# Delta-rule recurrence with the heads of a pair on the two column halves and block-diagonal steps

### What does this kernel compute?

```python
def rwkv7_scan(r, decay, k, v, kk, a):          # all (1, 256, 8, 64)
    def step(state, inp):                        # state (1, 8, 64, 64)
        r_t, w_t, k_t, v_t, kk_t, a_t = inp
        sa = jnp.einsum('bhvk,bhk->bhv', state, -kk_t)
        state = (state * w_t[:, :, None, :]
                 + sa[..., None] * (kk_t * a_t)[:, :, None, :]
                 + v_t[..., None] * k_t[:, :, None, :])
        return state, jnp.einsum('bhvk,bhk->bhv', state, r_t)
    ...
    _, y = lax.scan(step, state0, xs)
```

### Which lines change?

The two heads of a pair now lie in partitions 0 to 63 and 64 to 127 of one bank, written by matmuls on the two halves of the array's columns. GT becomes a block-diagonal 128x128 matrix per pair and chunk, so that a chunk step has 4 matmuls and not 8, and VectorE adds 128x256 elements and not 64x512. The state products come once, behind both groups. The outputs that need no state are made ahead of the steps, and the outputs of each chunk are accumulated into a bank of their own (psum[7]) right behind that chunk's step. The identity matmuls on r_e are replaced by an addition on VectorE. GpSimd makes one of the three spread operands, and clears the off-diagonal halves of GT once. The last block leaves out its last step, whose result nothing reads.

```diff
@@ in hgrn_stage, pool_part @@
+                steps_ = view(HT, HC * NCH, P)
+                G(pool.memset(steps_[0:64, :, 64:P], 0.0))
+                G(pool.memset(steps_[64:P, :, 0:64], 0.0))
+                tell(G, pool_to_pe)
@@ in rwkv_stage @@
-            GT = work.take(8, NCH, 64)
-            S = work.take(NCH + 1, 8, 64)
-            spread = work.take(2, 3, NCH, 64)
+            GT, H = view(HT, HC, NCH, P), work.take(HC, NCH, 64)
+            S = work.take(NCH + 1, HC, 64)
+            spread = work.take(2, 3, 2, NCH * 64)
-            Nt = view(2 * PANEL + 1024, 4, P)
+            Nt = view(X, 8, P)
-            P0, Pt0 = [work.take(4, P), view(X, 4, P)], [view(X + 512, 4, P), view(X + 1536, 4, P)]
+            Pt0 = [view(2 * PANEL + 2048 + 1024 * k, 8, P) for k in range(2)]
+            P0 = [work.take(8, P) for _ in range(2)]
-            R = Nt
+            R = view(X + 1536, HC, P)
+            QUADS = (range(0, 8, 2), range(1, 8, 2))
+            PAIRS = [(m, p) for m in range(HC) for p in range(2)]
@@ pe_part: the state products, once for all pairs, in place of once in each of the two groups @@
-                        for q, h in enumerate(heads):
-                            dve_to_pe.wait(pe)
...
-                            bank = act_banks.claim(pe)
-                            mm(bank[0:64, :], eye(h), flat(DI[:, h // 2])[base:base + 64, :], True, False)
-                            full(act_banks, mm(bank[0:64, :], Z[:, h, 0:64], flat(sp3[:, 0]), False, True))
-                            bank = act_banks.claim(pe)
-                            mm(bank[0:64, :], ke_tok[:, 64 * h:64 * h + 64], flat(sp3[:, 1]), True, False)
-                            full(act_banks, mm(bank[0:64, :], beta_tok[:, 64 * h:64 * h + 64], flat(sp3[:, 2]), False, True))
+                    for o in range(2):
+                        products(o)
+                        with_values(o)
                         for j in range(4):
...
+                            power_step(o, j)
+                    for m in range(HC):
+                        dve_to_pe.wait(pe)
+                        pool_to_pe.wait(pe)
+                        sp3 = spread[:, m % 2]
+                        bank = act_banks.claim(pe)
+                        mm(bank[:, :], ident, DI[:, m].rearrange("p c e -> p (c e)"), True, False)
+                        for p in range(2):
+                            ins = mm(bank[64 * p:64 * p + 64, :], Z[:, 2 * m + p, 0:64], sp3[:, 0, p, :], False, True)
+                        full(act_banks, ins)
+                        bank = act_banks.claim(pe)
+                        for k, left in ((1, ke_tok), (2, beta_tok)):
+                            for p in range(2):
+                                ins = mm(bank[64 * p:64 * p + 64, :], left[:, P * m + 64 * p:P * m + 64 * p + 64],
+                                         sp3[:, k, p, :], k == 1, k == 2)
+                        full(act_banks, ins)
@@ pe_part: outputs that need no state, ahead of the steps @@
+                    bank = dve_banks.claim(pe)
+                    for m, p in PAIRS:
+                        ins = mm(bank[64 * p:64 * p + 64, P * m:P * m + P], Z[:, 2 * m + p, 0:64], Y1[:, 2 * m + p, :], True, True)
+                    full(dve_banks, ins)
...
+                    sums = psum[7]
+                    for left, right in ((v_tok, Y2), (Z[:, :, 64:P], Y1)):
+                        for m, p in PAIRS:
+                            mm(sums[64 * p:64 * p + 64, P * m:P * m + P], left[:, 2 * m + p, :], right[:, 2 * m + p, :],
+                               m == 0 and right is Y2, False)
@@ pe_part: the steps, and the outputs of each chunk beside them @@
                     for c in range(NCH):
                         dve_banks.settled(pe)
-                        bank = dve_banks.claim(pe)
-                        for h in range(8):
-                            ins = mm(bank[0:64, 64 * h:64 * h + 64], GT[0:64, h, c, :], S[0:64, c, h, :], True, True)
-                        full(dve_banks, ins)
-                    for o in range(2):
-                        heads = range(o, 8, 2)
-                        bank = dve_banks.claim(pe)
-                        for q, h in enumerate(heads):
-                            mm(bank[0:64, P * q:P * q + P], eye(h), head(r_e, h, B), True, False)
-                            ins = mm(bank[0:64, P * q:P * q + P], Z[:, h, 0:64], Y1[:, h, :], False, True)
-                        full(dve_banks, ins)
-                        dve_banks.settled(pe)
-                        bank = dve_banks.claim(pe)
-                        for q, h in enumerate(heads):
-                            mm(bank[0:64, P * q:P * q + P], v_tok[:, h, :], Y2[:, h, :], True, False)
-                            mm(bank[0:64, P * q:P * q + P], Z[:, h, 64:P], Y1[:, h, :], False, False)
-                            for c in range(NCH):
-                                ins = mm(bank[0:64, P * q + CH * c:P * q + CH * c + CH], S[0:64, c, h, :],
-                                         R[0:64, q, CH * c:CH * c + CH], False, c == NCH - 1)
-                        full(dve_banks, ins)
-                        dve_banks.settled(pe)
+                        if c < NCH - 1 or B < NX - 1:
+                            bank = dve_banks.claim(pe)
+                            for m in range(HC):
+                                ins = mm(bank[:, 64 * m:64 * m + 64], GT[:, m, c, :], S[:, c, m, :], True, True)
+                            full(dve_banks, ins)
+                        for m, p in PAIRS:
+                            ins = mm(sums[64 * p:64 * p + 64, P * m + CH * c:P * m + CH * c + CH],
+                                     S[64 * p:64 * p + 64, c, m, :], R[64 * p:64 * p + 64, m, CH * c:CH * c + CH],
+                                     False, c == NCH - 1)
+                    ins.then_inc(recurrent_out_full.sem, 1)
+                    dve_banks.settled(pe)
@@ dve_part @@
+                    for o in range(2):
+                        masked(o)
+                        values_in(o)
+                        for j in range(4):
+                            power_in(o, j)
+                            if o == 0:
+                                steps_of(j)
+                        spread_out(o, 1)
+                    for m in range(HC):
+                        if m >= 2:
+                            dve.wait_ge(act_banks.full.sem, products0 + 2 * (HC * B + m - 1))
+                            spread_out(m, 1)
+                        spread_out(m, 2)
+                        tell(V, dve_to_pe)
...
+                    V(dve.tensor_tensor(R, quad(bk), r_e[:, :, P * B:P * B + P], ALU.add), dve_banks.freed)
+                    for c in range(NCH if B < NX - 1 else NCH - 1):
                         bk = dve_banks.take(dve)
-                        V(dve.tensor_tensor(S[0:64, c + 1], bk[0:64, :].rearrange("p (h e) -> p h e", e=64),
-                                            H[0:64, :, c, :], ALU.add), dve_banks.freed)
...
+                        V(dve.tensor_tensor(S[:, c + 1], bk[:, 0:256].rearrange("p (m e) -> p m e", e=64), H[:, :, c, :],
+                                            ALU.add), dve_banks.freed)
+                    recurrent_out_full.wait(dve)
+                    V(dve.tensor_copy(obT[:, :, P * B:P * B + P], psum[7][:, :].rearrange("p (m t) -> p m t", m=HC)))
+                    tell(V, recurrent_out_taken)
@@ act_part @@
+                    for m in range(HC):
+                        bk = act_banks.take(act)
+                        A(act.activation(GT[0:64, m, :, 0:64], bk[0:64, :].rearrange("p (c e) -> p c e", e=64), ACT.Copy))
+                        A(act.activation(GT[64:P, m, :, 64:P], bk[64:P, :].rearrange("p (c e) -> p c e", e=64), ACT.Copy),
+                          act_banks.freed)
+                        bk = act_banks.take(act)
+                        A(act.activation(H[:, m].rearrange("p c e -> p (c e)"), bk[:, :], ACT.Copy), act_banks.freed)
@@ a new pool_part @@
+            def pool_part():
+                for B in range(NX):
+                    dve_to_pool.wait(pool)
+                    for m in range(HC):
+                        n = HC * B + m
+                        if n >= 2:
+                            pool.wait_ge(act_banks.full.sem, act_at[0] + 2 * n - 2)
+                        for p in range(2):
+                            src = beta_tok[:, P * m + 64 * p:P * m + 64 * p + 64]
+                            G(pool.tensor_tensor(spread[:, m % 2, 0, p, :].rearrange("p (c e) -> p c e", e=64),
+                                                 mid(src, NCH), last(const("chunk_of"), 64), ALU.mult))
+                        tell(G, pool_to_pe)
```

More of the change, by code:

```diff
@@ L217, in build_program @@
         conv_rows_ready = signal("conv_rows_scaled")
+        recurrent_out_full = signal("recurrent_rows_in_psum")
+        recurrent_out_taken = signal("recurrent_rows_taken")
```

(91 more changed lines are left out.)

33 lines of the change are left out of this document (5 added, 28 removed).

### What did one profiled run look like?

One profiled execution on the slowest core, in us unless ns is written; L12 is line 12 of the kernel. 1 busy time (PEld: TensorE's weight loads), 2 busy tenths in 40 slices (PEclk: granted clock), 3 DMA queues, 4 the chain that ended last, 5 costly groups with the idle time before them and its releaser, 6 DMA issues.

```text
span 3045.5 us, 29805 instructions
## 1 busy us (share of the span) xinstructions
PE 2489.2 (82%) x11662; PEld 1331.0 (44%) x11662; DVE 900.3 (30%) x1732; ACT 314.7 (10%) x708; POOL 153.6 (5%) x140
## 2 busy tenths in 40 slices
PE   6979968777874788878777588668888999989999
PEld 3535542222221455323323166345654854446844
DVE  2784351010011564100101025552422200472201
ACT  2122120000001111000000011110001000111000
POOL 0550000000000000000000002000000000000000
PEclk8978979999997857899999888676768999989999
DMA  8284739999996132899999650100003433414432
GB/s 309 94 291 168 250 132 374 428 428 428 428 429 272 36 147 97 329 428 428 428 428 429 258 186 22 62 1 1 1 1 110 163 138 138 142 56 154 147 139 96
DMA packets 142613, 654.33 MB, mean 215 GB/s; under 512 B 8369, under 2 KB 24881, under 8 KB 117809
## 3 DMA queue, kind: packets, MB, share of 16 engines
q1 hardware_dynamic: 130704, 609.96, 50.4%
q0 software_dynamic: 6336, 23.07, 2.0%
q10 hardware_dynamic: 5472, 19.93, 1.6%
HBM read 619.38 MB, written 33.55 MB: 214 GB/s over the span
## 4 chain that ended last, share of the span: by engine, by line
PE 60%; DMA 24%; DVE 10%; issue 3%; ACT 1%; POOL 1%; SPq 1%; DVEq 0%; ACTq 0%; POOLq 0%
PE bank L300 57%; DMA big<-in_ex_down 22%; DVE big L303 1%; POOL big L773 1%; PE bank L673 1%; DMA big<-in_ex_gate 1%; DMA big<-in_mod_w 1%; SPq L1347 0%; DVE big L507 0%; DMA big<-results,bigi 0%; DVE big L773 0%; DVE big L720 0%; DMA big<-h_rows,bigi 0%; PE bank L812 0%; DVE big L804 0%
## 5 line engine op out<-in xcount | busy, mean ns | idle before, releaser
L300 PE MATMUL bank<-big 128*32 128x512 f32 (+13 forms) x10662 | 2332.7, 532 | 420.2 <-issue 157.8
L300 PEld LDWEIGHTS bank<-big 128*32 128x32 f32 (+6 forms) x10662 | 1203.2, 167 | 1475.7 <-issue 1260.2
L1613 DVE COPY big<-bank 128x512 f32<-128x512 f32 x32 | 22.1, 692 | 604.5 <-PE bank L1465 604.5
L303 DVE SCALAR_TENSOR_TENSOR big<-big 128x512 f32<-128x512 f32 (+5 forms) x141 | 129.1, 915 | 78.4 <-ACTq L285 72.0
L1605 DVE TENSOR_TENSOR big<-big,bank 128x512 f32<-128x512 f32 x32 | 34.7, 1083 | 281.8 <-PE bank L300 281.8
L1667 ACT ACTIVATE big<-bank 128x512 f32<-128x512 f32 x64 | 34.7, 594 | 598.5 <-PE bank L300 598.5
L625 DVE TENSOR_TENSOR big<-big,bank 128x512 f32<-128x512 f32 x16 | 11.0, 687 | 275.4 <-PE bank L300 275.4
L497 PE MATMUL bank<-big 128*128 128x128 f32 x176 | 33.1, 355 | 65.3 <-DVEq L285 64.4
L2349 DVE TENSOR_SCALAR big<-bank 128x256 f32<-128x256 f32 x64 | 27.2, 425 | 164.5 <-PE bank L300 164.5
L1660 ACT ACTIVATE big<-bank 128x512 f32<-128x512 f32 x32 | 19.1, 597 | 415.5 <-PE bank L300 415.5
L497 PEld LDWEIGHTS bank<-big 128*128 128x128 f32 x176 | 28.0, 186 | 69.0 <-DVEq L285 67.4
(11 more groups left out here) (258 smaller groups left out, 1078.5 us busy)
## 6 DMA issues: line engine op xcount, KB each, us to landing
big<-in_ex_gate SPq DMA_DIRECT2D x64, 2048.0 KB, 17.0
big<-in_ex_up SPq DMA_DIRECT2D x64, 2048.0 KB, 19.3
big<-in_ex_down SPq DMA_DIRECT2D x64, 2048.0 KB, 19.4
big<-in_mod_w SPq DMA_DIRECT2D x24, 2048.0 KB, 9.9
big<-in_w_up SPq DMA_DIRECT2D x16, 2048.0 KB, 8.9
big<-in_w_down SPq DMA_DIRECT2D x16, 2048.0 KB, 7.8
results<-big ACTq DMA_DIRECT2D x32, 512.0 KB, 10.1
big<-in_w_in_ar SPq DMA_DIRECT2D x7, 2048.0 KB, 8.0
```

Of the source, the lines that this page charges most:

```text
L300: return pe.matmul(out, lhsT, rhs, start=start, stop=stop, skip_group_check=True)
L303: return dve.scalar_tensor_tensor(out=out, in0=in0, scalar=scalar, in1=in1, op0=op0, op1=op1)
L1613: dve.tensor_copy(hidT[:, s].rearrange("p c t -> p (c t)"), psum[4][:, :]).then_inc(hT_sb, 1)
```

### How fast was the old version?

| | before |
|---|---|
| time, median of 3 runs | 3043.16 us (3038.46 to 3054.36) |
| profiled execution, its own time | 3047.37 us |
| span of the profiled execution | 3045.5 us |
| busy, share of the span | PE 2489.2 us (82%), VectorE 900.3 us (30%), ScalarE 314.7 us (10%), GpSimd 153.6 us (5%) |
| chain that ended last | PE 60%, DMA 24%, VectorE 10% |
| mean granted TensorE clock | 0.873 of full speed |

### What did the forecast say?

TensorE and VectorE hand work back and forth with no transfer in play, so block savings move the end: 16.5 + 28 - 1.5 + 7 = 50 us a block, 100 us for two, 3043 to 2943 us, range 2920 to 2972 us.

### Faster or slower?

New time over old: 0.9653, so faster.

| | before | after |
|---|---|---|
| time, median | 3040.81 us (4 runs, 3035.33 to 3054.36) | 2939.44 us (4 runs, 2917.41 to 2961.00) |
| profiled execution, its own time | 3047.37 us | 2936.08 us |
| span of the profiled execution | 3045.5 us | 2934.3 us |
| the stage: first transpose of block 0 to the first matmul behind block 1 | 281.6 us (2002.20 to 2283.79) | 178.4 us (1993.10 to 2171.54) |
| mean granted TensorE clock, whole span | 0.873 | 0.886 |

The kernel is faster: the ratio is 0.9653, with a 95% interval of 0.960 to 0.9705. The two medians lie 101.4 us apart, the two spans 111.2 us, and the stage lost 103.2 us between the two traces.

A forecast was written before the change was run, and what follows sets the result against it.

The forecast's parts named there:

- The outputs: Output matmuls behind the eight chunk steps, 35.4 us a block: about 5 us ahead and 2 us of copy stay, 28 us saved.
- longer steps: Chunk steps: each grows from 2.81 us to 3.0 us with output matmuls inside and VectorE hidden, 1.5 us a block lost.
- the price of the matmuls in a step: Chunk step: 4 state and 8 output matmuls at 0.25 us each (1.97 / 8), 3.0 us a step.
- The state products: State products of a block: 33 us become 16.6 us, 4 full matmuls and 24 on halves, 16.5 us saved.
- the pace of the pairs: State products: GpSimd's two spreads per pair, 1.46 us each, just fit under a pair's 4.1 us.
- The doublings: Doubling chains unchanged, near 20 us a group; one spread start gone, diagonals in VectorE's gaps, earlier second-group products: 7 us saved.
- The rival: Halves do not overlap, 1.2 GHz all block: 142 us a block, near 3045 us; chance within 0.5% 0.02, slower 0.02.

### Why was the prediction right, and where three of its terms were not?

The forecast was 2943 us (2920 to 2972), the measured time 2939.44 us, against 3040.81 us. It forecast 50 us a block and the traces show 51.6 us (53.6 and 49.5); but the terms missed in both directions and made each other good, which is in part luck.

**The outputs: right in kind, too small, and the main cause.** The forecast took 28 us for the output section less 1.5 us for longer steps, 26.5 us a block. The chunk steps and outputs went from 57 to 22 us, 35 us a block, two thirds of the stage's 103 us. With the output section alone put back behind the steps, in the old order, the kernel took 2978 us (ratio to before 0.977, for 0.965) and a block grew by 25 us: the outputs are about half of the gain by that run. In that run the same 24 wide and 64 small output matmuls of a block took 26.9 us of TensorE, one half after the other and at half clock; with the change the wide ones take 2.8 us and the small ones 0.9 us a step. The other 10 us were not isolated; what that run keeps of the change there is the 8 identity matmuls that are gone, the shorter addition in a step (steps 2.55 us apart for 2.81) and the last step that is left out.

The forecast left 31 us a block (5 us of wide matmuls, eight steps of 3.0 us, 2 us of copy), and 22 us were left. The 24 wide ones took 2.8 us of TensorE and not 5 us, at full clock and on two halves; the first three steps of a block came 1.7 us apart at full clock, and only the later ones 2.87 us; and the copy of block 0 ran beside the transposes of block 1.

**What failed in that term: the price of the matmuls in a step.** The forecast was "4 state and 8 output matmuls; at 0.25 us each (1.97 / 8) that is 3.0 us". The sum is near the 2.87 us measured at half clock, and both parts are wrong. Four block-diagonal matmuls take 1.97 us at half clock, just what eight small ones took: 0.49 us each. The eight outputs add 0.90 us, 0.11 us each, with neighbours on opposite quadrants; ordered by half they add 1.34 us. Made behind the steps they cost 4.5 to 5.0 us a block, so hiding them is the smaller part.

**Block-diagonal steps bring nothing.** With eight 64x64 matmuls on alternating quadrants in their place, and nothing else changed, a step took 1.28 us and not 1.69 us at full clock: 6 us over 15 steps. In that one execution the clock did not fall in the steps of block 0 and fell only as the last step of block 1 started, and the stage took 153.5 us and not 178.4 us; 17 us of these 25 lie in the steps and the outputs around them. The Trainium skill, "TensorEngine Tiling (Array Packing)", section "Key Properties", says that different tiles can load weights and multiply in parallel; the 0.69 us for these eight, where eight serial ones took 1.14 us before, agrees. The same section says that a change of the tiling mode drains TensorE; the block-diagonal step changes from 128x128 to 64x64 and back each time. No cost of such a drain is seen here: with the small outputs taken out of the steps the four matmuls still took 1.10 us and the steps came 1.69 us apart at full clock, as with them inside. So the price lies in the four matmuls themselves, 0.28 us each at full clock, where a single 64x64 one took 0.14 us.

**The state products: 16.5 us forecast, 16.5 and 15.4 us saved.** They took 35.8 and 34.7 us before, where the forecast had 33 us by twice the second group, and 19.3 us after, where it had 16.6 us. The mechanism, matmuls of the two halves side by side, is what pays: the 24 matmuls on 64 columns of a block took 25.7 us of TensorE before and 13.0 us after, where 24 serial ones at full clock would take 20.6 us (an estimate from the 1.72 us of two). Four identity matmuls in place of eight add a smaller part (9.9 us before, 5.5 us after). With the three matmuls of one head placed together the 24 still took 16.6 us, as the two halves went on overlapping, and 2.3 us a block were lost; no run took the overlap away.

What failed here is the pace of the pairs. The forecast held that GpSimd's spreads "just fit" under a pair and priced neither VectorE's own nor their slowing each other. VectorE needs four spreads a pair, and beside GpSimd each took 1.08 us and not 0.72 us: 8.66 us for two pairs. With all of GpSimd's made earlier, four took 2.87 us, the pairs came 3.78 us apart, and 1.3 to 1.6 us a block was gained. The Trainium skill, "SBUF — State Buffer", section "Who interferes with whom", says that a VectorE instruction with two SBUF inputs contends with a GpSimd instruction that reads SBUF; that is this case, and single spreads here took up to 1.42 us, where they take 0.69 us alone.

**The doublings: 7 us forecast, 2.8 us saved and 1.3 us lost.** The forecast counted one start of VectorE's spreads fewer, the step diagonals made in VectorE's gaps, and an earlier start of the second group's products. A part of the gain shows in block 0. In block 1 the first 20 products ran at 1.2 GHz, 8.90 us for 4.73 us. That is a mark of this execution and not of the change: in the traces of four variants in which the clock also fell in the steps of block 0, the same products took 4.73 to 4.87 us. In all six variants that phase of block 1 took 42.7 to 45.8 us, 3.5 to 6.6 us less than before, which is under the 7 us of the term even so. Which of the three parts fell short stays open.

**The rival** (no overlap and 1.2 GHz throughout, 3045 us) did not come about: the halves overlapped, and the granted clock in the stage rose from 0.72 to 0.77.

### What carries over to other kernels?

Work that needs no result of a serial chain is to be made ahead of the chain, and what needs one link of it right behind that link: here that took the 57 us of steps and outputs of a block down to 22 us, little more than the chain itself. Count a matmul's cost by its weights and by where its neighbours lie, not by the number of matmuls: four on the whole array took 1.10 us, eight on two alternating quadrants 0.69 us. When VectorE and GpSimd prepare operands side by side, price both with the other running, or let the free one work ahead.

### What did the runs show of the hardware?

A record without gaps does not keep TensorE at 2.4 GHz. In the block-diagonal steps of block 0 it was busy 18.46 of 18.50 us, almost all of it beside weight loads (17.29 us), and the granted clock was 0.58. With eight quadrant matmuls in each step it was busy 7.75 of 8.90 us in block 0 and the clock stayed at 1.00; in block 1 it was busy 8.15 of 9.10 us and the clock was 0.86. No run shows whether the other matmuls or the shorter steps made the difference.

The fallen clock can outlast the steps: with the change as it stands the next block's products cost 4.2 us more. It is not a rule: in four of the variants they did not, and with the output section put back they were slow in block 0, with no steps ahead.

Matmuls on opposite halves or quadrants of the array ran side by side. On two halves, 24 of 512 columns took 13.0 us for 25.7 us; a part of it by the clock. On two quadrants, 64x64 ones of 16 columns took 0.11 us each for 0.23 us at half clock, and those of 64 columns 0.09 us for 0.14 us at full clock (0.69 / 8 and 1.14 / 8).

Two engines that read SBUF side by side slowed each other: VectorE's spread of 128x512 went from 0.72 to 1.08 us on average, GpSimd's from 1.04 us (beside VectorE instructions that read PSUM) to 1.42 us.
